# Value products one unit later, gated rows turned three items behind, and the first two items of a chunk multiplied together

## The diff under test

- In the attention, TensorE now does: turning of unit u, value product of unit u-1, scores of unit u+2. The turning's PSUM bank alternates between 3 and 7 from unit 22 to 31, and the turning there waits for the copy of two units before. Each tile's scaling on VectorE moves behind the next unit. Units 0 to 13 instead of 0 to 14 lie among the items.
- The gated rows get three buffers instead of two and are turned three items behind instead of two.
- The first two items of the key, value, gate and attention-query chunks are multiplied step by step together, each contraction step for both items; the query chunk is left as it was. The gate chunk's retention work of tiles 0 and 1 is placed among these steps.
- ScalarE writes the first four high parts of the next chunk's weights ahead of the counting of that item, and the maxima of units 0 and 1 come earlier on VectorE.

```diff
@@ -2429,7 +2429,7 @@
         for j in range(4):
-            last = self.nc.tensor.transpose(self.core.ps[:, 3, j * P:(j + 1) * P], self.gr[:, r % 2, j * P:(j + 1) * P], self.cst["ident"])
+            last = self.nc.tensor.transpose(self.core.ps[:, 3, j * P:(j + 1) * P], self.gr[r % 3][:, j * P:(j + 1) * P], self.cst["ident"])
         return last
@@ -2483,7 +2483,7 @@
         dve.wait_ge(act_read, silu_at)
-        gr = self.gr[:, r % 2, :]
+        gr = self.gr[r % 3][:, :]
         nc.vector.tensor_tensor(gr, gr, self.core.ps[:, 6, :], ALU.mult).then_inc(self.o_read, 1)
@@ -2523,6 +2523,9 @@
         return 4 + u % 2 if u < 4 * RH else 2 * (u % 2)
+
+    def turn_bank(self, u):
+        return 4 if u >= 4 * RH else 3 if u > 21 and u % 2 == 0 else 7
 
@@ -2545,14 +2548,13 @@
         if u:
-            pe.wait_ge(self.t_out_act, u)
+            pe.wait_ge(self.t_out_act, u if u < 23 or u >= 4 * RH else u - 1)
         if u == 4 * RH:
             pe.wait_ge(self.s_free, u)
         elif u > 4 * RH:
             pe.wait_ge(self.t_out_dve, u - 4 * RH)
         for b in range(t + 1):
-            bank = 7 if t < 4 else 4 + b // 4
-            last = self.nc.tensor.transpose(self.core.ps[:, bank, b % 4 * P:(b % 4 + 1) * P], self.pr[:, u % 2, b * P:(b + 1) * P], self.cst["ident"])
+            last = self.nc.tensor.transpose(self.core.ps[:, self.turn_bank(u) + b // 4, b % 4 * P:(b % 4 + 1) * P], self.pr[:, u % 2, b * P:(b + 1) * P], self.cst["ident"])
         last.then_inc(self.t_done, 1)
@@ -2568,9 +2570,10 @@
         self.turn(pe, u)
+        if u:
+            self.values(pe, u - 1)
         if u + 2 < self.many:
             self.scores(pe, u + 2)
-        self.values(pe, u)
 
@@ -2610,10 +2613,10 @@
             self.turned_low(dve, u)
+        if u and u % RH == 0:
+            self.scaled(dve, chain, u // RH - 1)
         if u + 2 < self.many:
             self.maximum(dve, chain, u + 2)
-        if u % RH == RH - 1:
-            self.scaled(dve, chain, u // RH)
 
@@ -2627,7 +2630,7 @@
         k = min(t + 1, 4)
-        self.nc.scalar.activation(self.pT[:, u % 2, 0:k, :], self.core.ps[:, 7 if t < 4 else 4, 0:k * P].rearrange("p (b q) -> p b q", q=P),
+        self.nc.scalar.activation(self.pT[:, u % 2, 0:k, :], self.core.ps[:, self.turn_bank(u), 0:k * P].rearrange("p (b q) -> p b q", q=P),
                                   ACT.Copy).then_inc(self.t_out_act, 1)
@@ -2641,8 +2644,9 @@
 
-EARLY = {4: ((0,), (1, 2)), 5: ((3, 4), (5, 6)), 6: ((7, 8), (9, 10)), 7: ((11, 12), (13, 14))}
-ROWS_AFTER = {23: 0, 25: 1, 27: 2, 32: 3, 40: 4, 48: 5, 56: 6, 63: 7}
+EARLY = {4: ((), (0, 1)), 5: ((2, 3), (4, 5)), 6: ((6, 7), (8, 9)), 7: ((10, 11), (12, 13))}
+LATE = 14
+ROWS_AFTER = {23: 0, 25: 1, 27: 2, 33: 3, 41: 4, 49: 5, 57: 6}
 
@@ -2675,8 +2679,8 @@
         for t in range(TB):
-            turns += [(K_, t)] + ([(G_, t - 2)] if t >= 2 else [])
-        turns += [(G_, TB - 2), (G_, TB - 1)]
+            turns += [(K_, t)] + ([(G_, t - 3)] if t >= 3 else [])
+        turns += [(G_, TB - 3), (G_, TB - 2), (G_, TB - 1)]
         place = {what: n for n, what in enumerate(turns)}
@@ -2792,47 +2796,75 @@
                         pe.wait_ge(q_out, TB)
+                    if u == 22:
+                        pe.wait_ge(q_out, TB)
                     att.head(pe, u)
 
                 def turn_free(what):
                     if place[what]:
                         pe.wait_ge(turn_out, place[what])
 
-                for n, (c, t) in enumerate(items):
-                    last = n - 3 if c != A_ else n - 2
+                def bank_free(n):
+                    last = n - 3 if items[n][0] != A_ else n - 2
                     if n >= 3:
                         if items[last][0] in (V_, G_):
                             pe.wait_ge(act_read, last - 2 * TB + 1)
                         else:
                             pe.wait_ge(dve_read, roped[last + 1])
-                    if c == G_:
+
+                def pair(n, first, last):
+                    for k in range(first, last):
+                        steps(n, k, k + 1)
+                        steps(n + 1, k, k + 1)
+
+                for n, (c, t) in enumerate(items):
+                    if c == Q_ or t > 1:
+                        bank_free(n)
+                    elif t == 0:
+                        bank_free(n)
+                        bank_free(n + 1)
+                    if c == G_ and t == 0:
+                        turn_free((K_, 0))
+                        ret.turn_keys(pe, 0).then_inc(turned, 1)
+                        pair(n, 0, 4)
+                        ret.scores(pe, 0, turn_out, place[K_, 0])
+                        pair(n, 4, 5)
+                        turn_free((K_, 1))
+                        ret.turn_keys(pe, 1).then_inc(turned, 1)
+                        pair(n, 5, KD)
+                    elif c == G_ and t == 1:
+                        ret.outputs(pe, 0)
+                        ret.scores(pe, 1, turn_out, place[K_, 1])
+                    elif c == G_:
                         turn_free((K_, t))
                         ret.turn_keys(pe, t).then_inc(turned, 1)
                         steps(n, 0, 3)
-                        if t >= 2:
-                            turn_free((G_, t - 2))
-                            ret.turn_outputs(pe, t - 2).then_inc(turned, 1)
+                        if t >= 3:
+                            turn_free((G_, t - 3))
+                            ret.turn_outputs(pe, t - 3).then_inc(turned, 1)
                         if t >= 1:
                             ret.outputs(pe, t - 1)
                         steps(n, 3, 5)
                         ret.scores(pe, t, turn_out, place[K_, t])
                         steps(n, 5, KD)
                     elif c == A_:
-                        if t < 2:
-                            turn_free((G_, TB - 2 + t))
-                            ret.turn_outputs(pe, TB - 2 + t).then_inc(turned, 1)
+                        if t < 3:
+                            turn_free((G_, TB - 3 + t))
+                            ret.turn_outputs(pe, TB - 3 + t).then_inc(turned, 1)
                         if t == 0:
                             ret.outputs(pe, TB - 1)
+                        if t == 0:
+                            pair(n, 0, KD)
                         if t >= 2:
                             attending(n, t)
-                        else:
-                            steps(n, 0, KD)
-                    else:
+                    elif c == Q_ or t > 1:
                         steps(n, 0, KD)
+                    elif t == 0:
+                        pair(n, 0, KD)
                     if n and items[n - 1][0] == Q_:
                         turn_free(items[n - 1])
                         turn_rows(n - 1).then_inc(turned, 1)
-                for u in range(15, TB * RH):
+                for u in range(LATE, TB * RH):
                     unit(u)
@@ -2840,6 +2872,8 @@
                         att.turn_rows(pe, ROWS_AFTER[u])
+                att.values(pe, TB * RH - 1)
+                att.turn_rows(pe, TB - 1)
 
@@ -2875,6 +2909,9 @@
                         top.decide(dve, chain, s)
+                    if n == A_ * TB + 4:
+                        att.maximum(dve, chain, 0)
+                        att.maximum(dve, chain, 1)
                     if STEPS[n] == STEPS[n + 1]:
@@ -2884,9 +2921,6 @@
                     first, second = EARLY[j + 2] if j + 2 in EARLY else ((), ())
-                    if j + 2 == 4:
-                        att.maximum(dve, chain, 0)
-                        att.maximum(dve, chain, 1)
                     for u in first[0:1]:
@@ -2897,12 +2931,15 @@
                         att.rows_of(dve, chain, u)
+                    if j == -1:
+                        dve.wait_ge(turned, place[G_, TB - 3] + 1)
                     if j + 1 in range(NP_):
                         top.above_at(dve, chain, j + 1)
                     for u in second[1:]:
                         att.rows_of(dve, chain, u)
-                for u in range(15, TB * RH):
+                for u in range(LATE, TB * RH):
                     att.rows_of(dve, chain, u)
+                att.scaled(dve, chain, TB - 1)
 
@@ -2964,35 +3001,37 @@
 
-                highs(0)
+                highs(0, 0, KD)
                 for n in range(N):
                     c, t = items[n]
                     if c == G_:
                         turn_done((K_, t))
                         ret.keys_out().then_inc(turn_out, 1)
-                        if t >= 2:
-                            turn_done((G_, t - 2))
-                            ret.outputs_out(t - 2).then_inc(turn_out, 1)
+                        if t >= 3:
+                            turn_done((G_, t - 3))
+                            ret.outputs_out(t - 3).then_inc(turn_out, 1)
                         if t >= 1:
                             ret.squares(act, t - 1)
-                    elif c == A_ and t < 2:
```

(33 more changed lines are left out.)

## The program it belongs to

```python
def retention(q, k, v, gate):                       # chunks of 128 rows, 8 heads of 64
    ...
    scores = jnp.einsum('bnchd,bnmhd->bnhcm', qf, kf) * decay_in[None, None]
    inner = jnp.einsum('bnhcm,bnmhd->bnchd', scores, vf)
    ...
    cross = jnp.einsum('bnchk,bnhkv,hc->bnchv', qf, prev, xi)
    o = (inner + cross).reshape(B, S, H, d)
    o = o * lax.rsqrt(jnp.mean(o * o, axis=-1, keepdims=True) + EPS)
    o = o * jax.nn.silu(gate.astype(f32).reshape(B, S, H, d))

def dsa_attention(q, k, v, qi, ki, wi):             # 8 heads, one key head; blocks of 128 queries
    ...
    _, sel = lax.top_k(iscore, k_sel)               # 256 keys per query
    ...
    logits = jnp.einsum('bthd,btkd->bhtk', qb, k_g).astype(jnp.float32) * d ** -0.5
    logits = jnp.where(valid[:, None], logits, -1e30)
    p = jax.nn.softmax(logits, axis=-1).astype(v.dtype)
    return jnp.einsum('bhtk,btkd->bthd', p, v_g)

def second_block(x, ...):
    hn = rms_norm_2(h, mix_norm_pre[l])
    proj = hn @ w_in[l]
    rq, rk, rv, rg, aq, ak, av, iq, ik, iw = split_columns(proj)
    rq, rk, aq, ak = rope of each
    ret_out = retention(rq, rk, rv, rg)
    att_out = dsa_attention(aq, ak, av, iq, ik, iw)
    mixed = jnp.concatenate([ret_out, att_out], axis=-1) @ w_out[l]
    ...
```

## The kernel as it stood

| what | value |
|---|---|
| time, median of 3 runs | 3145.8 us (3137.72 to 3147.8) |
| time of the profiled execution | 3149.47 us, span 3147.6 us |
| TensorE matmul busy | 2908.5 us, 92% of the span |
| TensorE weight load busy (overlaps the matmuls) | 2406.1 us, 76% |
| VectorE busy | 1315.5 us, 42% |
| ScalarE busy | 1044.2 us, 33% |
| GpSimd busy | 989.9 us, 31% |
| mean granted TensorE clock | 0.963 |
| the phase of the change | 1725 to 2272 us of the span |

### One profiled run, no edit

The page is one execution under the profiler, slowest core; times in us unless marked ns, Lnnn a source line. Parts: engine busy times, 40 slices in busy tenths (PEclk is TensorE's granted clock), DMA queues, the critical chain, the costliest instruction groups (busy, mean ns, idle before and its releaser), DMA issues. The chain is left out here.

```text
span 3147.6 us, 36590 instructions
## 1 busy us (share of the span) xinstructions
PE 2908.5 (92%) x14048; PEld 2406.1 (76%) x14048; DVE 1315.5 (42%) x2088; ACT 1044.2 (33%) x1863; POOL 989.9 (31%) x668
## 2 busy tenths in 40 slices
PE   2999999999999999999997998868999999998998
PEld 2878888787788888877886676657877888886877
DVE  6646556322610000013648885554545332323143
ACT  3215545101510000024545564435443222222243
POOL 2011122434533333235531223320063333332454
PEclk9999999999999999999999998889999999999999
DMA  5531111323411111133410121000051111112242
GB/s 183 195 101 28 34 41 58 97 67 107 142 39 47 47 47 50 30 121 117 158 61 21 54 88 54 27 1 1 21 188 54 47 53 47 47 47 74 99 146 91
DMA packets 196110, 230.24 MB, mean 73 GB/s; under 512 B 11656, under 2 KB 140808, under 8 KB 195976
## 3 DMA queue, kind: packets, MB, share of 16 engines
q1 hardware_dynamic: 195976, 228.44, 22.6%
HBM read 203.24 MB, written 25.17 MB: 73 GB/s over the span
## 5 line engine op out<-in xcount | busy, mean ns | idle before, releaser
L133 PE MATMUL psum<-sb_h_hi,sb_w_hi 128*128 128x512 f32 x1792 | 708.9, 396 | 13.8 <-POOL sb_w_lo L928 8.6
L135 PE MATMUL psum<-sb_h_hi,sb_w_lo 128*128 128x512 f32 x1792 | 701.1, 391 | 0.0
L134 PE MATMUL psum<-sb_h_lo,sb_w_hi 128*128 128x512 f32 x1792 | 700.7, 391 | 0.0
L1539 POOL TENSOR_TENSOR sb_out_lo<-sb_out_raw,sb_out_hi 128x512 fp32r<-128x512 f32 (+1 forms) x180 | 323.1, 1801 | 516.7 <-ACT sb_out_hi L1529 516.5
L133 PEld LDWEIGHTS psum<-sb_h_hi,sb_w_hi 128*128 128x128 f32 x1792 | 338.6, 189 | 86.5 <-POOL sb_w_lo L928 9.7
L133 PE MATMUL psum<-sb_out_hi,sb_a_hi 128*128 128x512 f32 x960 | 382.9, 399 | 19.2 <-DVE sb_a_lo L1534 10.6
L135 PEld LDWEIGHTS psum<-sb_h_hi,sb_w_lo 128*128 128x128 f32 x1792 | 338.3, 189 | 71.6
L134 PEld LDWEIGHTS psum<-sb_h_lo,sb_w_hi 128*128 128x128 f32 x1792 | 338.8, 189 | 68.4
L926 POOL TENSOR_SCALAR sb_w_hi<-sb_w_raw 128x1024 fp32r<-128x1024 f32 x97 | 102.8, 1059 | 893.8 <-PE psum L135 614.9
L134 PE MATMUL psum<-sb_out_lo,sb_a_hi 128*128 128x512 f32 x960 | 379.4, 395 | 0.0
L135 PE MATMUL psum<-sb_out_hi,sb_a_lo 128*128 128x512 f32 x960 | 379.0, 395 | 0.0
(11 more groups left out here) (391 smaller groups left out, 4302.2 us busy)
## 6 DMA issues: line engine op xcount, KB each, us to landing
sb_w_raw<-in_w_up SPq DMA_DIRECT2D x44, 512.0 KB, 3.8
sb_late_w<-in_w_ada SPq DMA_DIRECT2D x32, 512.0 KB, 4.9
sb_w_raw<-in_w_in SPq DMA_DIRECT2D x56, 256.0 KB, 2.9
sb_w_raw<-in_w_ffn_gate SPq DMA_DIRECT2D x22, 512.0 KB, 3.9
sb_w_raw<-in_w_ffn_up SPq DMA_DIRECT2D x22, 512.0 KB, 3.8
sb_out_raw<-in_w_ffn_down SPq DMA_DIRECT2D x22, 512.0 KB, 3.5
sb_out_raw<-in_w_ffn_down SPq DMA_DIRECT2D x44, 256.0 KB, 3.1
sb_out_raw<-in_w_down SPq DMA_DIRECT2D x22, 512.0 KB, 3.3
```

Of the source, the lines that this page charges most:

```text
L133: nc.tensor.matmul(out, stationary.hi, moving.hi, start=start, stop=False)
L134: nc.tensor.matmul(out, stationary.hi, moving.lo, start=False, stop=False)
L135: return nc.tensor.matmul(out, stationary.lo, moving.hi, start=False, stop=stop)
L1539: self.nc.gpsimd.tensor_tensor(w.lo, raw, w.hi.bitcast(F32), ALU.subtract).then_inc(self.w_lo, 1)
```

## A guess before measuring

TensorE was taken to bound the changed stage, with at most 79 us of idle time to gain. Gains of 50 us, less 9 us of new waits, plus 3 us of clock, made 44 us: 3145.8 - 44 = 3102 us, range 3080 to 3123.

## On the chip

The kernel needs nearly the same time, 0.49% less.

The changed kernel takes 3125.2 us (median of 11 runs, 3118.93 to 3131.7), the kernel before 3143.16 us on the same chips. The ratio is 0.9951, with a 95% interval from 0.9936 to 0.9965: about 18 us or 0.5% faster, where 44 us were forecast, and 2 us above the range that was given. The profiled execution's span is 3123.4 us.

A forecast was written before the change was run, and what follows sets the result against it.

The forecast's parts named there:

- 3 us of clock: In the changed stage: the clock, at 0.8 in three slices, may recover where gaps go; 3 us of gain.
- Value products, 20 us forecast: Attention: with the value product one unit later, 20 of its 25.3 us of waits for the probabilities' copy go.
- Gated rows, 21 us forecast: Turning of the gated rows: one more item of distance takes off 21 of 25.4 us of waits.
- Pairs, 9 us forecast: Weight split: pairing two items halves the pace of split steps asked for, taking 9 of 13.9 us.
- 9 us for waits behind these: Changed stage: 9 us lost to waits coming up behind those removed, as VectorE and ScalarE work in fixed order.
- The slower side, by the tail: Tail: late scores' chain adds 1 us to each of 49 units, gains shrink to 35 us: about 3160 us; slower 0.03.

## Looking back

### Why the prediction was wrong: the idle time it counted as gain stayed

The prediction took each group of TensorE's waits that a part of the diff went at, 25.3 us at the value products, 25.4 us at the turning of the gated rows and 13.9 us at the weight split, and booked most of it as gain: 20 + 21 + 9 us, less 9 us for new waits, plus 3 us of clock, 44 us in all. The direction was right, and so was the statement that TensorE bounds the phase and that all of the gain is on the path. The kernel became 18 us faster. The main cause of the difference, with its number: TensorE's idle time in the phase did not fall, it was 79.3 us before and is 80.7 us after. The waits moved, because they came less from the order of TensorE's own work than from the pace of VectorE, ScalarE and GpSimd, and the next instruction that depends on these took them over. In the gate chunk this was shown: with the top-k search's twelve counting steps on VectorE and ScalarE left out there, the changed kernel takes 28.1 us less. In the attention chunk it is read from the trace and was not shown by a run. The gain is in what counted as busy, 467.7 us before and 450.3 us after. Of that, the part at the low level of the clock (granted 0.50) was 75.7 us before and 59.2 us after in the profiled executions, which is worth about 8 us at half the pace (an estimate from these figures); the other 9 us are then not clock: the same products fill less time at full clock, with fewer short gaps hidden between them. Point by point:

- **Value products, 20 us forecast.** The value product of a unit was moved behind the next unit's turning, to part it from ScalarE's copy of the probabilities. It does: TensorE's waits for this copy at the value products went from 25.3 us to 0.5 us. But a turning also waits for the copy of the unit before it, and in the attention chunk this copy is late because ScalarE stands before a sum that waits for VectorE's comparison, which waits for GpSimd's marks. The changed kernel's timeline (start, length, engine, line, what, and in brackets the idle time before it and its releaser):

```profile
2062.83 0.72 POOL L2360 TENSOR_SCALAR sb_bias<-sb_eq 128x640 f32<-128x640 f32 x1
2063.59 0.68 DVE L2336 TENSOR_SCALAR sb_gt<-sb_bias,sb_sign,sb_need 128x768 bf16<-128x768 f32 x1 [5.50 <-POOL sb_bias L2360]
...
2064.31 0.84 ACT L2341 ACTIVATE sb_gt<-sb_gt 128x768 bf16<-128x768 bf16 x1 [4.25 <-DVE sb_gt L2336]
...
2065.15 0.26 ACT L2633 ACTIVATE sb_probs_T<-psum 128x128 f32<-128x128 f32 x1
...
2065.55 0.45 PE L2557 MATMUL psum<-sb_consts,sb_probs 128*128 128x128 f32 x1 [7.93 <-ACT sb_probs_T L2633]
```

  GpSimd ends its marks at 2063.55 us, VectorE's comparison had been waiting 5.50 us for them, ScalarE's sum 4.25 us for the comparison, and the turning 7.93 us for the copy behind the sum. So 25.6 us stand at the turnings where 25.3 us stood at the products. The four turnings with the long waits follow each other at 15.9, 17.9 and 17.7 us (2065.55, 2081.43, 2099.29, 2117.01 us), where the longest value wait of an item came at 16.5 and 17.4 us before (2073.94, 2090.42, 2107.83 us). The first three of these waits, 7.93, 5.23 and 6.19 us, each end with a copy that comes right behind a marking sum of ScalarE; the fourth, 3.70 us, does not. With the attention's part alone the kernel was 10.6 us faster. What is left of the gain lies in fewer short gaps between a unit's products, in the longest wait for the exponential, 6.3 us before and 2.7 us after, and in the clock; the runs do not part these. That the marking (the steps on GpSimd, VectorE and ScalarE that mark the chosen keys of a tile) holds the units is read from this chain; that moving it in the order frees them was not shown: with the copy alone ahead of the sum the waits were 21.1 us and with the whole marking behind the units 19.7 us, and neither time could be told from the changed kernel's. The step that failed was to take the copy as ready one unit later, without asking what ScalarE does ahead of it. What the phase would take without the marking was not tried.

- **Gated rows, 21 us forecast.** The gated rows were turned three items behind instead of two. The wait for their scaling went, all of its 25.4 us. In the version with this part alone 19.4 us came back, at the retention's outputs, which wait for the scores, and at the keys' copy, and it was 7 us faster. Both stand behind counting steps: without the twelve counting steps in the gate chunk these waits are zero in the changed kernel, and it takes 3097.15 us, 28.1 us less. This is the largest single cause that was measured; how much the same steps cost in the kernel before was not tried. The step that failed was to read the line that waited last as the line that sets the pace.

- **Pairs, 9 us forecast.** The first two items of a chunk were multiplied step by step together, to ask for the split weights at half the pace. The pairs alone gave nothing (ratio 1.0007, 0.9997 to 1.0018). In the key chunk the term was right, 5.8 us there alone. But the first product of a pair needs two PSUM banks free at once, and the second of them holds a later product than the first, which VectorE or ScalarE has yet to read. At the value chunk VectorE was late as well, in the changed kernel's timeline:

```profile
1827.55 2.67 POOL L2950 TENSOR_TENSOR sb_w_lo<-sb_w_raw,sb_w_hi 128x512 fp32r<-128x512 f32 x2 [36.35 <-ACT sb_w_hi L2981]
...
1829.05 1.18 DVE L2326 SCALAR_TENSOR_TENSOR sb_cand<-sb_fell,sb_later 128x6 int32<-128x6 int32 x1
1830.27 4.31 DVE L2303 TENSOR_SCALAR sb_masks<-sb_bias,sb_cand 128x640 bf16<-128x640 f32 x4
...
1835.78 0.68 DVE L2893 TENSOR_TENSOR sb_rotated<-psum,sb_tables 128x512 f32<-128x512 f32 x1
...
1837.28 0.77 PE L133 MATMUL psum<-sb_w_hi,sb_h_hi 128*128 128x512 f32 x1 [8.11 <-DVEq L2896]
```

  VectorE reads the seventh key item out at 1835.78 us and the pair starts at 1837.28 us, after 8.11 us of idleness. In the kernel before the same steps went like this:

```profile
1826.74 0.17 DVE L2326 SCALAR_TENSOR_TENSOR sb_cand<-sb_fell,sb_later 128x6 int32<-128x6 int32 x1
...
1826.95 2.34 DVE L2303 TENSOR_SCALAR sb_masks<-sb_bias,sb_cand 128x640 bf16<-128x640 f32 x4
...
1830.47 0.69 DVE L2859 TENSOR_TENSOR sb_rotated<-psum,sb_tables 128x512 f32<-128x512 f32 x1
```

  A choice of bits takes 0.17 us there and 1.18 us here, four comparisons 2.34 us there and 4.31 us here, since GpSimd is now at work on the low parts (from 1827.55 us), as ScalarE makes the first high parts ahead of its counts. The Trainium skill, page SBUF — State Buffer, section Who interferes with whom, says that a VectorE instruction with two inputs in SBUF contends with a GpSimd instruction that reads SBUF, as the two engines share a pair of ports under an exclusive lock. The trace agrees for the choice of bits, which has two such inputs; in the kernel before it also takes 1.21 us once GpSimd's low parts run (1833.85 us), only there it comes after VectorE has read the item out. That the earlier high parts do this was read from the two orders, it was not run by itself. At the attention chunk's start the pair waits, too (the changed kernel's timeline):

```profile
2008.85 1.65 ACT L2981 ACTIVATE sb_w_hi<-sb_w_raw 128x512 fp32r<-128x512 f32 x3
...
2009.44 1.23 DVE L2477 TENSOR_TENSOR sb_scores<-psum,sb_tables 128x1024 f32<-128x1024 f32 x1
...
2010.93 0.57 ACT L3034 ACTIVATE sb_gate_rows<-psum 128x512 f32<-128x512 f32 x1
...
2011.60 1.09 PE L2432 MATMUL psum<-sb_consts,sb_gate_rows 128*128 128x128 f32 x4 [11.99 <-ACT sb_gate_rows L3034]
```

  Counts and high parts keep ScalarE from the gate function of the last gate item until 2010.93 us, and VectorE comes to the retention's scores at 2009.44 us; TensorE had waited 12.0 us, where it waited 7.8 us before. The counts are not the main cause of this one: without them 9.2 of the 12.0 us stay, as ScalarE then waits 5.51 us for the weights' DMA before the high parts. Nor is all of it the pair's. An unpaired first item waits there as well, since the retention's outputs stand ahead of it and need those scores, but for 6.0 us in the version with the gated rows' part alone.

- **9 us for waits behind these.** This is the term that was mis-sized most. The waits that are new or have moved are 25.6 us at the turnings, 12.0 us at the attention chunk's start, 8.3 us for the keys' copy, 8.1 us at the value chunk's pair and 6.1 us for the retention's scores, 60 us together. They took over nearly all of the 64.6 us (25.3 + 25.4 + 13.9) that the change went at. The busy shares that it rested on, 341.4 and 277.5 of 547.0 us for VectorE and ScalarE, are averages; what counts here is that these engines work in order through steps that wait for each other. The Trainium skill, page PSUM — Partial Sum Buffer, section Engine vs sequencer instructions, states the same of the queues: those of ScalarE, VectorE and GpSimd are strictly first in, first out. The trace agrees: ScalarE's copy of 0.26 us at 2065.15 us lies behind 4.25 us of waiting for something that it does not use.

- **3 us of clock.** The granted clock is 0.92 in the mean over the phase before and after, but less of TensorE's work fell into the low stretches, 59.2 us instead of 75.7 us. The term can't be sized from single executions: in the two kernels that only order ScalarE's or VectorE's work in the attention chunk otherwise this time was 74 and 57 us. Where the gaps did go, without counting in the gate chunk, the granted clock of that chunk rose from 0.87 to 0.98.

- **The slower side, by the tail.** The prediction named as the strongest way to a loss that the scores now come last in a unit and their maximum, exponential and copy late. It did not come: the eight units of the seventh tile take 26.72 us where they took 26.96 us. But there is little room left: in that tile of the changed kernel a copy ends at 2210.76 us and the turning that needs it starts at 2210.93 us.

The parts hardly act on each other. The ratios alone, 0.9968, 0.9979 and 1.0007, multiply to 0.9954; all together were measured at 0.9951 (0.9936 to 0.9965). The change without its pairs was not built; by these ratios it would be no slower.

### What to carry to other kernels

Before a wait is booked as gain, look at what the releasing engine did ahead of the release: here the copy, the scores and the bank's reader stood behind steps of the top-k's search and marking on other engines, or behind weights that had not arrived, and 60 us of waits went on to the next dependent instruction. A cheap test is to leave the suspected work out of one stage and to look which waits go. It gives no usable kernel, but it showed where 28 us stood, where the three reorderings of TensorE's work had gained 18. And two items multiplied together ask for their banks together, so the reader of the item before must be early, not only the weights.

### What the runs showed of the hardware

- The idle times of TensorE's two queues must not be added. A late operand of the value products stood as 25.3 us in the matmul queue and as 44.5 us in the weight load queue, for the most part the same gaps. And a shorter busy time of one line is no gain by itself: over eight units at full clock the value products were busy 14.01 us before and 13.16 us after, and the units became 0.24 us shorter. The Trainium skill, page TensorE: Matmul & The Clock Gate, section Step-by-step: what each phase is for, says that weight loads are drawn ahead of running matmuls. The trace does not contradict it: here the late operand was the stationary one, and its load waited 64 times.
- A small VectorE operation on 6 columns took 0.17 us by itself and up to 1.21 us while GpSimd subtracted 128x512 tiles (1.30 us each in the median).
- The granted clock in the gate chunk was 0.87 in the mean with the gaps of the changed kernel, and 0.98 once the counting steps and with them most gaps were gone. The low level is 1.2 of 2.4 GHz. The chunk became 24.5 us shorter with 14.9 us less idle time, so a gap there cost more than itself.
